# State-space set-up loads and small operations, the attention gate's last unit, and the feed-forward ends in a two-layer fused kernel

## The edit

State space: the order of the first small loads is changed, B waits for the second half of x, and the second weight unit waits for the real part of B alone. The small operations are put in two chains that alternate, where each operation waits for its own predecessor only. Three quarters of the X4 copies, instead of half, are on ScalarE. The skip gain is added by two identity products on TensorE, from eight scaled copies on ScalarE, and not by VectorE. The first block of the gate product (w_glu) takes its input in pairs of rows as they come. Attention: the fourth gate unit is moved from before the softmax to behind the value products, in two halves, and its weights are split in a later place. Feed-forward: the down product of block 8 is held back, so that three second products lie behind the last gate and up product; the buffers of the hidden values go from two to three.

```diff
-U_QK, U_AZ, U_AV, U_AOUT = 16, 24, 28, 32
+U_QK, U_AZ, U_AV, U_ALAST, U_AOUT = 16, 24, 27, 31, 32
...
-    return kh if j == 0 else 3 * j - 1 + kh
+    return kh if j == 0 else 3 * j - 1 - (j == NF - 1) + kh
...
-    return 3 * j + 4 if j < NF - 1 else 3 * NF - 1
+    return 3 * j + 4 + 2 * (j == NF - 3) if j < NF - 1 else 3 * NF - 1
...
+        KD = Z[:, KT - 1, :].rearrange("p (m c) -> p m c", m=KT)
...
-                    if j:
+                    if j and j != NF - 2:
+                        if j == NF - 1:
+                            down(l, f, NF - 3)
                         down(l, f, j - 1)
...
-            eng.wait_ge(sem["b_in"], 32)
+            eng.wait_ge(sem["b_re_in"], 16)
             columns(w, 256)
...
-            for cb in (12, 13, 14, 15):
+            for cb in (12, 13, 14):
                 columns(w, cb * 256)
             for n in range(2):
                 for kh in range(2):
                     block4(w, kh, 2048 + n * 512)
+            columns(w, 15 * 256)
...
             def lags():
 
 
+                eng.wait_ge(sem["x4_there_b"], 1)
                 eng.wait_ge(sem["x4_there_v"], 1)
+                eng.wait_ge(sem["gain_d_there"], 1)
+
+                for h in range(2):
+                    o = P[2 + h].rearrange("p (m l) -> p m l", m=4)[:, :, 0:32]
+                    mm(o, IDENT, KD[:, 4 * h:4 * h + 4, :], start=True, stop=False, skip_group_check=True)
                 for j in range(NJ):
                     m, r = j // 4, slice(32 * (j % 4), 32 * (j % 4) + 32)
                     o = P[2 + m // 4][r, (m % 4) * 128:(m % 4) * 128 + 128]
                     for ri in range(2):
-                        last = mm(o, CT[:, ri, j, :], (BRE, BIM)[ri][:, j, :], start=ri == 0, stop=ri == 1, skip_group_check=True)
+                        last = mm(o, CT[:, ri, j, :], (BRE, BIM)[ri][:, j, :], start=False, stop=ri == 1, skip_group_check=True)
                 last.then_inc(sem["lags_there"], 1)
 
             def turn_lags():
 
                 eng.wait_ge(sem["lags_full"], 1)
+                eng.wait_ge(sem["lags_copied"], 1)
                 for m in range(KT):
                     last = nc.tensor.transpose(P[2 + m // 4][:, (m % 4) * 128:(m % 4) * 128 + 128], KTS[:, m, :], IDENT)
...
-            eng.wait_ge(sem["y_raw"], NB)
-            for cb in range(4):
-                linear(U_GLU + cb, [cb], RH, RL, ready="r_lo" if cb == 0 else None)
+
+            eng.wait_ge(sem["lo_split"], parts_of(U_GLU))
+            wh, wl = weights(U_GLU, KT)
+            free(0)
+            for k in range(KT):
+                if k % 2 == 0:
+                    eng.wait_ge(sem["r_lo"], pe.next("r_lo"))
+                    for h in range(2):
+                        cc = slice(h * 128, h * 128 + 128)
+                        for kk in (k, k + 1):
+                            last = mm3(P[0][:, h * T:h * T + T], wh[:, kk, cc], wl[:, kk, cc], RH[:, kk, :], RL[:, kk, :],
+                                       kk == 0 and h == 0, kk == KT - 1)
+            last.then_inc(sem["unit_used"], 1)
+            holds(0, "glu_sig")
+            for cb in range(1, 4):
+                if cb == 2:
+                    eng.wait_ge(sem["y_raw"], NB)
+                linear(U_GLU + cb, [cb], RH, RL)
                 holds(cb, "glu_sig")
...
+            def last_gate(h):
+
+
+                if not h:
+                    eng.wait_ge(sem["lo_split"], parts_of(U_ALAST))
+                    eng.wait_ge(sem["masked"], NH - 1)
+                wh, wl = weights(U_ALAST, KT)
+                cc = slice(h * 128, h * 128 + 128)
+                for k in range(KT):
+                    last = mm3(P[4][:, h * T:h * T + T], wh[:, k, cc], wl[:, k, cc], RH[:, k, :], RL[:, k, :], k == 0, k == KT - 1)
+                if h:
+                    last.then_inc(sem["unit_used"], 1)
+                    holds(4, "bank_read_a")
+
             def weigh_late():
 
                 busy[6], busy[7] = ("p_there", NH - 1), ("p_there", NH)
-                eng.wait_ge(sem["bank_read_a"], pe.now("bank_read_a"))
+                eng.wait_ge(sem["bank_read_a"], v_there)
                 for h in range(4, NH):
                     weigh(h)
 
-            for n in range(4):
+            for n in range(3):
                 linear(U_AZ + n, [n], RH, RL)
                 holds(n, "bank_read_a")
...
             for i in range(NH):
                 rows(U_AV + 2 * (i // 4), i // 2 % 2, i // 2, i % 2, "bank_read_a")
+                if i == NH - 1:
+                    v_there = pe.now("bank_read_a")
+                    last_gate(0)
                 if i:
                     turn(i - 1)
                 if i == 4:
-                    v_there = pe.now("bank_read_a")
-                    eng.wait_ge(sem["bank_read_a"], v_there)
+                    eng.wait_ge(sem["bank_read_a"], pe.now("bank_read_a"))
                     weigh(0)
                     weigh(1)
                 elif i == 6:
@@ -733,6 +777,7 @@
                     weigh(3)
                 if i and i + 1 < NH:
                     score(i + 1)
+            last_gate(1)
             turn(NH - 1)
             out_rows(U_AOUT, N_FFN[0], R2H, R2L, between=weigh_late)
...
-                    d = u0 + u_down(j - 1)
-                    down(f, d, j - 1, 0, 0)
-                    down(f, d, j - 1, 0, 1)
-                    if j < NF - 1:
-                        down(f, d, j - 1, 1, 0)
-                        down(f, d, j - 1, 1, 1).then_inc(sem["unit_used"], 1)
+                    if j < NF - 2:
+                        d = u0 + u_down(j - 1)
+                        for a in range(2):
+                            for n in range(2):
+                                last = down(f, d, j - 1, a, n)
+                        last.then_inc(sem["unit_used"], 1)
+
+                for j in (NF - 3, NF - 2):
+                    for n in range(2):
+                        down(f, u0 + u_down(j), j, 0, n)
                 e = u0 + u_down(NF - 1)
                 down(f, e, NF - 1, 0, 0).then_inc(sem["acc_done"], 1)
                 holds(0, "resid")
                 down(f, e, NF - 1, 0, 1).then_inc(sem["acc_done"], 1)
                 holds(1, "resid")
-                down(f, d, NF - 2, 1, 0)
-                down(f, d, NF - 2, 1, 1).then_inc(sem["unit_used"], 1)
+                for j in (NF - 3, NF - 2):
+                    down(f, u0 + u_down(j), j, 1, 0)
+                    down(f, u0 + u_down(j), j, 1, 1).then_inc(sem["unit_used"], 1)
                 down(f, e, NF - 1, 1, 0).then_inc(sem["acc_done"], 1)
...
-            eng.dma_start(CE[:], A["c_early"]).then_inc(sem["consts_in"], 16)
+            eng.dma_start(LDT[64:96, :], A["ssm_log_dt"][0].rearrange("(j g) -> j g", g=2)).then_inc(sem["ldt_in"], 16)
             for i, n in enumerate(("ssm_a_re", "ssm_a_im")):
                 eng.dma_start(SPW[32 * i:32 * i + 32, :], A[n][0].rearrange("(j g) p -> j (g p)", g=2)).then_inc(sem["ssm_rows_in"], 16)
-            eng.dma_start(LDT[64:96, :], A["ssm_log_dt"][0].rearrange("(j g) -> j g", g=2)).then_inc(sem["ldt_in"], 16)
+            eng.dma_start(CE[:], A["c_early"]).then_inc(sem["consts_in"], 16)
...
+            nc.scalar.preload_act_table(ACT.Sin)
...
+            for m in range(KT):
+                fn(KD[:, m, :], EYE, ACT.Copy, scale=PAR[:, ROW["ssm_d"] + m:ROW["ssm_d"] + m + 1]).then_inc(
+                    sem["gain_d_there"] if m == KT - 1 else act.raised(), 1)
...
+            eng.wait_ge(sem["unit_used"], 3)
+            for q in range(4):
+                for s in range(CL):
+                    dst = X4[32 * s:32 * s + 32].rearrange("p (m q) c -> p q m c", q=4)[:, q, 4:6, :]
+                    src = P[2][32 * q:32 * q + 32, :].rearrange("p (m c i) -> p i m c", m=2, i=CL)[:, CL - 1 - s]
+                    fn(dst, src, ACT.Copy).then_inc(sem["x4_there_b"] if q == 3 and s == CL - 1 else act.raised(), 1)
...
-            for b in range(3):
+            for b in range(NB):
                 y_out(b)
-            for b in range(3):
                 y_high(b)
-            y_out(3)
-            y_high(3)
...
             exps(0)
             exps(1)
+            split_hi()
             for h in range(NH):
...
+                if h == NH - 1:
+                    nc.scalar.preload_act_table(ACT.Silu)
                 turned_out(h)
...
+            eng.wait_ge(sem["unit_used"], U_ALAST + 1)
+            fn(Z[:, NH - 2:NH, :], two(P[4][:]), ACT.Silu).then_inc(act.raised("bank_read_a"), 1)
...
-                        if not a:
+                        if not a and j < NF - 1:
                             split_ffn(f, 3 * j + 3)
...
+                            fn(HHI[:, j % 3, :, tok(a)], two(P[6 + a][:, 0:T]), ACT.Copy).then_inc(act.raised("h_hi"), 1)
+                    split_ffn(f, 3 * j + (4 if j < NF - 1 else 3))
...
+            def put(ins, s=None):
+
+                ins.then_inc(dve.raised(s), 1)
+                return dve.last, dve.now(dve.last)
+
```

(151 more changed lines are left out.)

85 lines of the change are left out of this document (30 added, 55 removed).

## What the kernel has to compute

```python
def s5_mixer(h, w_in, a_re, a_im, log_dt, b_re, b_im, c_re, c_im, d_skip, w_glu, b_glu, w_out):
    u, z = split(h @ w_in)                       # 1024 each
    dt = exp(log_dt)
    mag = exp(a_re * dt)
    ab_re, ab_im = mag * cos(a_im * dt), mag * sin(a_im * dt)
    den = a_re * a_re + a_im * a_im
    f_re = ((ab_re - 1) * a_re + ab_im * a_im) / den
    f_im = (ab_im * a_re - (ab_re - 1) * a_im) / den
    s = scan over time with decay ab, input f * (b @ u)      # complex, 64 groups x 64 states
    y = gelu(real(c @ s) + d_skip * u)
    y = y * sigmoid(y @ w_glu + b_glu)
    return (y * silu(z)) @ w_out

def moba_mixer(h, w_in, q_gain, k_gain, w_out):              # one block at 256 tokens: causal softmax
    q, k, v, z = split(h @ w_in)                 # 8 heads of 128
    o = softmax(rope(norm(q)) @ rope(norm(k)).T * 128 ** -0.5) @ v
    return (o * silu(z)) @ w_out

def swiglu(x, w_gate, w_up, w_down):             # d_ff 2816
    return (silu(x @ w_gate) * (x @ w_up)) @ w_down

for l in range(2):
    x = x + 0.5 * swiglu(rmsnorm(x), ...)
    x = x + hybrid_mixer(rmsnorm(x), ...)
    x = x + 0.5 * swiglu(rmsnorm(x), ...)
return rmsnorm(x)
```

## The kernel as it stood

| | |
|---|---|
| device time, median of 3 | 1396.78 us |
| the profiled execution | 1397.03 us, span 1395.2 us |
| TensorE busy | 1356.2 us (97%) |
| VectorE busy | 872.1 us (63%) |
| ScalarE busy | 714.5 us (51%) |
| granted TensorE clock, mean | 0.993 |
| DMA | 242.63 MB, mean 174 GB/s |
| chain that ended last | PE 88%, DVE 8%, ACT 2% |

### One profiled run, no edit

The page is one execution under the profiler, slowest core; times in us unless marked ns, Lnnn a source line. Parts: engine busy times, 40 slices in busy tenths (PEclk is TensorE's granted clock), DMA queues, the critical chain, the costliest instruction groups (busy, mean ns, idle before and its releaser), DMA issues.

```text
span 1395.2 us, 21979 instructions
## 1 busy us (share of the span) xinstructions
PE 1356.2 (97%) x9498; PEld 1248.8 (90%) x9498; DVE 872.1 (63%) x1013; ACT 714.5 (51%) x938; POOL 55.9 (4%) x68
## 2 busy tenths in 40 slices
PE   6988999989999999999999999999999999999998
PEld 5988979868999989999899998999989999899997
DVE  6999776556555566867645556555556857755553
ACT  3999566455444454364444445444455345544443
POOL 1002000000000001300000000000000400000000
PEclk9999999989999999999999999999999999999999
DMA  9105555345655565455565655555566445665552
GB/s 261 63 31 175 181 195 178 126 137 182 196 198 196 181 197 181 129 171 180 177 198 197 197 195 182 185 192 181 182 210 197 152 129 185 196 198 191 182 181 91
DMA packets 180387, 242.63 MB, mean 174 GB/s; under 512 B 7546, under 2 KB 144004, under 8 KB 180292
## 3 DMA queue, kind: packets, MB, share of 16 engines
q1 hardware_dynamic: 178260, 234.92, 51.5%
q0 software_dynamic: 1744, 6.10, 1.5%
q10 hardware_dynamic: 288, 0.22, 0.1%
HBM read 240.17 MB, written 1.05 MB: 173 GB/s over the span
## 4 chain that ended last, share of the span: by engine, by line
PE 88%; DVE 8%; ACT 2%; issue 1%; DMA 0%; ACTq 0%; DVEq 0%
PE P L404 86%; DVE WL L1375 1%; PE P L439 1%; ACT WH L954 1%; DMA LDT<-in_ssm_log_dt 0%; DVE X L1587 0%; ACT L1261 0%; DVE Y L1411 0%; DVE X L1397 0%; DVE TMPC L1573 0%; DVE TMPC L1570 0%; DVE TMPD L1540 0%; DVE TMPD L1571 0%; DVE RL L1387 0%; PE P L661 0%
## 5 line engine op out<-in xcount | busy, mean ns | idle before, releaser
L1375 DVE TENSOR_TENSOR WL<-RAW,WH 128x2048 fp32r<-128x2048 f32 (+1 forms) x211 | 480.7, 2285 | 308.7 <-ACT WH L954 307.8
L404 PE MATMUL P<-RH,WH 128*128 128x256 f32 x1856 | 516.9, 279 | 4.8 <-DVE RL L1387 4.8
L404 PE MATMUL P<-RL,WH 128*128 128x256 f32 x1856 | 514.2, 277 | 0.0
L404 PE MATMUL P<-RH,WL 128*128 128x256 f32 x1856 | 514.2, 277 | 0.0
L954 ACT ACTIVATE WH<-RAW 128x2048 fp32r<-128x2048 f32 x214 | 406.3, 1902 | 194.8 <-DMA RAW<-in_ffn_w_down 88.9
L404 PEld LDWEIGHTS P<-RH,WH 128*128 128x128 f32 x1856 | 350.1, 189 | 6.5 <-ACT YG L1109 4.9
L404 PEld LDWEIGHTS P<-RL,WH 128*128 128x128 f32 x1856 | 350.1, 189 | 1.6
L404 PEld LDWEIGHTS P<-RH,WL 128*128 128x128 f32 x1856 | 349.7, 188 | 0.0
L404 PE MATMUL P<-WH,HHI 128*128 128x512 f32 x352 | 137.6, 391 | 1.4 <-DVE HLO L1387 1.4
L404 PE MATMUL P<-WH,HLO 128*128 128x512 f32 x352 | 138.6, 394 | 0.0
L404 PE MATMUL P<-WL,HHI 128*128 128x512 f32 x352 | 138.0, 392 | 0.0
(11 more groups left out here) (296 smaller groups left out, 1434.7 us busy)
## 6 DMA issues: line engine op xcount, KB each, us to landing
RAW<-in_ffn_w_gate SPq DMA_DIRECT2D x88, 512.0 KB, 4.2
RAW<-in_ffn_w_up SPq DMA_DIRECT2D x88, 512.0 KB, 5.5
RAW<-in_ffn_w_down SPq DMA_DIRECT2D x44, 1024.0 KB, 4.9
RAW<-in_w_in SPq DMA_DIRECT2D x36, 1024.0 KB, 5.1
RAW<-in_attn_w_in SPq DMA_DIRECT2D x16, 1024.0 KB, 5.4
RAW<-in_ssm_w_in SPq DMA_DIRECT2D x8, 1024.0 KB, 9.1
RAW<-in_w_out SPq DMA_DIRECT2D x8, 1024.0 KB, 5.1
RAW<-in_ssm_w_glu SPq DMA_DIRECT2D x4, 1024.0 KB, 6.9
```

Of the source, the lines that this page charges most:

```text
L404: return nc.tensor.matmul(*a, **k)
L1375: V.tensor_tensor(WL[:, s, 0:width], RAW[:, s, 0:width], WH[:, s, 0:width].bitcast(f32), SUB).then_inc(sem["lo_split"], 1)
```

## Measured

Faster: a run takes 0.63% less time than it did.

The changed kernel took 1386.81 us (median of 4, 1386.09 to 1387.57), beside 1396.03 us for the kernel before (1394.52 to 1397.35): a ratio of 0.9937, 95% interval 0.9924 to 0.9949, or 9.2 us less. The profiled execution's span went from 1395.2 to 1384.7 us, 10.5 us less (the profiled execution of the kernel before took 1397.03 us, 1.0 us above the median, which is most of what lies between the two differences). The forecast was 1384.3 us.

What follows compares the result with a forecast made beforehand. TensorE was taken to bound the kernel, busy for 1356.2 of 1395.2 us. Terms of 1 + 3.5 + 4 + 4 = 12.5 us off 1396.8 gave 1384.3 us, range 1378 to 1391.

Steps and rivals of the forecast that it cites:

- The direction and the bound: Whole kernel: TensorE bounds it, busy 1356.2 of 1395.2 us; faster by over 0.2% at 0.93, slower at 0.02.
- The state-space set-up: State space: new first loads and interleaved vector operations shorten a VectorE chain, TensorE beside it almost without gap; 1 us.
- The gate product: First block's input taken in pairs: 36 of 48 products run in the 4.8 us wait; net 3.5 us.
- a slow stretch that may shrink: Gate product: work behind the first block's wait, at granted clock 0.50, may shrink; no size of its own.
- A new wait in front of the second block: Gate product: second block's weights are split only after the last high half, so TensorE waits some 2.5 us.
- Attention: Gate unit, about 5.3 us, moves into the last softmax wait; with part of the slow stretch regained, 4 us.
- The new wait ahead of the first weighing: Attention: a weight split (1.8 + 2.3 us) stands there, so the chain starts only some 2.5 us earlier.
- the ways to lose: Strongest: ScalarE's copies delay later work, and new gaps at first weighing and second gate block bring half clock; 1400 us.
- The feed-forward ends: Twice the filler covers the waits for HLO (1.4 us) and RL (3.0 us); 4 us of 4.4.
- The sum: Whole kernel: 1 + 3.5 + 4 + 4 = 12.5 us off 1396.8 us.

## Looking back

### Why the prediction was right, and where a step of it failed

**Main cause.** The time fell by 9.2 us (1396.0 to 1386.8 us; the span by 10.5 us) because waits of TensorE were taken away at three places, in attention together with work that it had done at half clock. In attention the fourth gate unit fills the last waits of the softmax: with that unit back in front the stage takes 141.6 us instead of 138.1 us. At the feed-forward ends the held second products fill the waits for the hidden values and for the next input: with the old order the first three blocks take 3.4 us more, and the span grows by 3.8 us. In the state-space set-up the two alternating chains of small vector operations end 6.2 us earlier than the single one did: with one chain again the set-up ends 2.8 us later, and the kernel takes 0.9959 instead of 0.9937 of the time before. 3.5, 3.5 and 2.5 us, with 0.3 us from the gate product and 0.7 us in the mixers, which were not changed, and the last block, are the 10.5 us. For the gate unit and the held products this is shown by the traces alone: the timed differences, about 2 us each, lie within their intervals.

**The direction and the bound were right.** The prediction started from TensorE being busy for 1356.2 of 1395.2 us, and looked for gains only in the remaining 39 us and in work at half clock. Idle time fell by 5.7 us and busy time by 4.8 us. Of the latter some 3.1 us are clock: in the gate product and around the softmax TensorE was busy at half clock for 6.0 and 6.9 us before, and for 3.4 and 3.4 us after; half of the difference is the estimate. The rows are those of the kernel before (first two) and of the changed kernel, with TensorE's busy time behind the comma and the granted clock, 0.50, third from the end:

```profile
130.65:137.48 6.83, 6.04 (x28) 6.07 (x29) 6.83 (x6) 6.80 (x6) 4.54 (x3) 0.50 0.15 28
287.67:297.90 10.23, 6.91 (x19) 5.23 (x20) 4.89 (x9) 4.64 (x10) 0.00 (x0) 0.50 0.24 83
```

```profile
135.92:139.33 3.41, 3.41 (x18) 3.41 (x18) 2.51 (x3) 3.38 (x5) 3.41 (x7) 0.50 0.18 70
251.97:255.38 3.41, 3.41 (x11) 2.94 (x12) 1.73 (x6) 0.98 (x2) 0.00 (x0) 0.50 0.00 0
```

**The state-space set-up was put at 1 us; it gave 2.5 us.** The mechanism was named, a shorter vector chain beside a busy TensorE and ScalarE filled by the moved copies, and the term was mis-sized. It was put low because TensorE was said to work beside that chain almost without a gap; but two waits of TensorE in the set-up, 2.4 us for the X4 operand and 1.3 us for the lags' blocks, could go, and did. In their place 1.3 us came as a wait for the turned B, behind the copies on ScalarE. That the copies cost time was right: with them and the skip gain back on VectorE, and the chains kept, the set-up ends earlier still (78.54 us, against 80.2 to 80.7 us in five kernels with the copies on ScalarE) without any of these waits. Four kernels thus show the two parts of the set-up apart, beside its other small edits: the lags' blocks, the end of the set-up, are turned at 83.23 us with neither, at 83.54 us with the copies and the other loads, at 78.54 us with the chains and the other loads, and at 80.71 us with all. The chains did the work and the copies took part of it back. The other first loads gave about 0.3 us in the trace, which no kernel tried alone: TensorE's first product came at 8.87 instead of 9.21 us, and waits for the constants now, which are asked for last.

**The gate product was put at a net 3.5 us; this step failed.** It gave 0.3 us in the traces. Its terms do not give the net either: 4 us, for 36 of the first block's 48 products run in its old wait, less 2.5 us for a new wait are 1.5 us, and the other 2 us were left to a slow stretch that may shrink. The first block now takes its input in pairs of rows as they come, and the 36 products did run in the old wait, but it shrank only from 4.8 to 2.0 us, as the last low half of the input came 6.3 us behind the end of the state-space products (130.42 - 124.10 us), while in the kernel before the block had started 4.8 us behind it. A new wait in front of the second block was foreseen, at 2.5 us and for its weights; it was 3.2 us, and not the weights but a bank of PSUM was the last to come free. In sum TensorE waited 5.2 us with the pairs and 4.8 us without. ScalarE reads the last input gate from that bank, behind two high halves and a table load. ScalarE's timeline in the changed kernel shows it:

```profile
129.55 3.70 ACT L1004 ACTIVATE WH<-RAW 128x2048 fp32r<-128x2048 f32 x2
133.26 1.28 ACT L1130 ACT_TABLE_LOAD   x1
134.56 0.60 ACT L1130 ACTIVATE Z<-P 128x512 f32<-128x512 f32 x1
```

TensorE's timeline has the product that waited for it:

```profile
135.30 0.36 PE L410 MATMUL P<-RH,WH 128*128 128x256 f32 x1 [3.20 <-ACT Z L1130]
```

The weights' low half had ended at 133.83 us. With the second block in another bank the wait was 1.4 us, then for the weights. The Trainium skill's page "ScalarE activation tables: per-element evaluation and per-set limits" says in the section "What a function is on this engine" that two functions in different sets are one table load of 1283 ns apart; the 1.28 us in the trace agree.

The pairs also made this chain on ScalarE later. It ended 11.1 us behind the end of the state-space products (135.16 - 124.10 us), and 10.0 us behind it (133.65 - 123.64 us) with the first block in one piece again. With the pairs VectorE takes the third low half, which waits for ScalarE, ahead of its share of the last block's copies, and ScalarE's last gelu waits for these. VectorE's copies in the changed kernel start 1.0 us behind the end of the state-space products, and the gelu waits:

```profile
125.14 3.32 DVE L1741 COPY YG<-P 32x128 f32<-32x128 f32 x8
```

```profile
128.49 0.43 ACT L1169 ACTIVATE YG<-YG 128x256 f32<-128x256 f32 x1 [0.79 <-DVE YG L1741]
```

With the block in one piece the copies start at once:

```profile
123.68 3.28 DVE L1729 COPY YG<-P 32x128 f32<-32x128 f32 x8 [4.16 <-PE P L410]
```

The gain of 0.3 us is thus the clock's and not the pairs'. From the end of the state-space products to the first output product it is 29.5 us before (126.67 to 156.13 us), 29.2 us with the pairs (124.10 to 153.34 us) and 28.1 us with the block in one piece again (123.64 to 151.77 us). TensorE's busy time at half clock in it is 6.0, 3.4 and 3.2 us. Less half of that, an estimate of the stage at full clock, it is 26.4, 27.5 and 26.5 us: the pairs cost about 1 us. In the three other kernels that keep the pairs, the bank and the copies it is 27.4 to 27.6 us so counted.

**Attention was put at 4 us and gave 3.5 us.** Here the mechanism was read, though how much the slow stretch would give back had no row of its own. The new wait ahead of the first weighing, put down to the weight split, was 2.46 us; TensorE's waits for the weighed scores fell from 5.9 to 3.8 us, and the one for the input of the output product rose from 1.2 to 1.6 us. The stretch at half clock behind the softmax (0.60 from 290 to 300 us) went, for 1.00 in the changed kernel, and a shorter one came behind the new wait (0.75 from 250 to 254 us), where the prediction had named it only among the ways to lose. With the gate unit back in front of the softmax, TensorE waits 5.9 us for the weighed scores again and runs at 0.50 from 285 to 295 us.

**The feed-forward ends were put at 4 us of 4.4.** The waits for the low half of the hidden values went entirely (1.4 us) and those for the low half of the next input fell from 3.0 to 1.8 us. That is 2.6 us; the first three blocks became shorter by 3.5 us, and what gave the other 0.9 us no row shows.

**The sum** was 12.5 us, and the traces have 10.5: 1.5 us too little in the set-up, 3.2 us too much in the gate product, 0.5 us too much in each of the other two, and 0.7 us that no term had. That it came so near is in part luck, as 2.2 us of the errors cancel; the timed gain was 9.2 us.

### What to carry to other kernels

Before work is moved into a wait, look for what the next product behind it needs: its weights, its bank and the clock. Here the first block of a product was started 4.8 us earlier and the stage gained 0.3 us, because the second one waited for a bank that another engine still had to read, and the order that let the first one start early made that engine later by 1 us. Two remedies for the same wait should be tried one at a time: the shorter vector chain alone freed TensorE, and copies moved to a second engine for the same end gave a new wait on that engine. With the copies moved back the kernel took 0.9905 of the time before, with another bank for the second block 0.9912, and with the whole change 0.9937.

### What was not expected of the hardware

**Small vector operations overlap when each waits only for the last but one.** VectorE's timeline of the changed kernel:

```profile
18.05 0.20 DVE L1595 TENSOR_SCALAR SP<-SP 128x64 f32<-128x64 f32 x1
18.16 0.19 DVE L1521 TENSOR_TENSOR SP<-SP 128x32 f32<-128x32 f32 x1
18.28 0.20 DVE L1598 TENSOR_SCALAR SP<-SP 128x64 f32<-128x64 f32 x1
18.39 0.17 DVE L1525 TENSOR_SCALAR SP<-SP 128x32 f32<-128x32 f32 x1
```

Each lasts 0.17 to 0.20 us and the next starts after 0.11 us. In the kernel before, where each waited for the one before it, six dependent ones took 1.33 us, or 0.22 us each. The Trainium skill's page "VectorE: DVE Perf Modes", in the section "Two Vector instructions with no wait between them", says that a held instruction starts only when every earlier Vector instruction has finished; whether one is held goes by the partitions at which its operands start, and here all start at the first. The trace agrees, as none of these is held: the starts are 0.11 us apart, though each does wait, for the last but one.

**Behind the same wait different amounts of work ran at half clock.** TensorE waited 4.77 us at the gate product in the kernel before, and again with the first block in one piece. Before, the clock was granted in full nearly to the wait's end (0.92 from 126.67 to 131.40 us), and the half clock fell on the work behind it, to about 137.5 us. With the block in one piece it was at half already during the wait (0.50 from 126 to 130 us; the wait ended at 128.41 us) and back before 132 us, so that 3.2 us of work ran at half clock and not 6.0 us.

```profile
126.67:131.40 4.73, 0.00 (x1) 0.00 (x0) 4.34 (x13) 4.36 (x11) 2.15 (x4) 0.92 0.96 341
```

In the kernel with the copies back on VectorE the half clock began between two waits of 2.45 and 2.56 us and lasted to beyond 139 us. A gain of 1 us at such a place can be hidden by this: of the 2.2 us that the set-up of that kernel was ahead, 0.5 us reached the output product.

**The first mixer, which no kernel here changes, took one of two lengths.** From the last normalization transpose ahead of it to the first behind it, it was 156.9 to 157.1 us in four of the eight traces and 158.1 to 158.5 us in the other four, in no order that follows the edits (156.9 us in the changed kernel, 158.3 us before). In these two traces TensorE was busy throughout, at a granted clock of 1.00 and with no wait of it listed. The second mixer varied too, from 156.9 to 159.7 us. What decides it was not tried.
